# Index loop begun behind the state products, and x kept in DRAM while eight more value tiles use its room

## The chip, the cores and the metric

The program runs on one core of a Trainium2 chip. The metric is the device time of one execution in microseconds (us), lower is better. Three runs of the kernel before took 3232.5 to 3235.7 us, median 3232.77.

## The reference, cut to what matters

Two layers of a decoder trunk for a prompt of 1024 tokens and 32 sample tokens (8 sequences of 4), width 1024. One layer is

```
h = RMSNorm(x) * (1 + scale1) + shift1
P = h @ w_in                                    # columns for all mixers
A: sparse attention: an indexer (4 heads of 64, relu) scores all keys,
   the best k = 256 keys of each query are attended (sample tokens:
   4096 cached keys per sequence, found through a page table)
B: Mamba-2 scan: y = (states and inputs) ; rmsnorm(y * silu(z)); new states are outputs
C: trailing means of four widths, a small product, a scale
x = x + gate1 * (concat[A, B, C] @ w_out)
x = x + gate2 * SwiGLU(RMSNorm(x) * (1 + scale2) + shift2)
```

with, for a sample token of sequence b, the part that the change touches:

```
sc[t, s]  = sum_h w[t, h] * relu(q_idx[t, h] . k_idx[s])      # index loop: all 4096 cached keys
idx       = top 256 of sc[t]                                   # search
o         = softmax(q . k[idx]) @ v[idx]                       # sample attention
```

The kernel attends all cached keys with a mask in place of a gather of 256, so all key and value rows of the pages are read.

## The kernel before, in words

Activations lie with channels on the 128 partitions and the 1056 tokens (TOK: 1024 prompt, 32 sample) in the free direction: x is 8 tiles of 128x1056 at O_X, the tile that the trace calls "stream"; nearly everything else is in "arena"; raw weights are in "weights", their two parts in w_hi and w_lo. Five engines run hand-written programs that meet only at semaphores: PE (L828 on), ACT, DVE (L2051 on), POOL (indirect and other DMAs, L610 on) and SP (weights). Each engine executes its program in the order in which it is written, and that alone sets the order of the work. PE hands banks of PSUM to ACT through the ring `A` (banks 0 to 2) and to DVE through the ring `Dr` (banks 3 to 5); `open` waits until the bank's last content has been read, `wait_read` until banks have been read. Banks 6 and 7 (XB, YB) are used directly.

A layer goes through these stages (times of layer 0 / layer 1 in the profile):

1. w_in: 17 weight units, each split into hi and lo by ACT (L1610) and DVE (L2062) and used in three products per tile (L865). The scan of B runs between them. Near the end POOL writes the final state (p_ssm), then loads pool_w and the sample states.
2. Index part (306 to 407 / 1889 to 1982). Behind the transposed keys and the pooled means, the sample states are transposed (16 transposes, copied by ACT, L1820), then four state products (L1254; DVE forms the new states in L2522) alternate with prompt index tiles. `index_pairs` (PE L1247, ACT L1827, DVE L2496 and L2498) is one prompt index tile per head: 40 tiles in all, two per pair; ACT's relu result goes through a buffer of two, which DVE frees. Then come the state outputs (L1260 and L1263: 16 products with 8 columns and 4 small ones; DVE `sample_outputs`, L2342, and the product with silu(z), L2529), `queries_placed` (L2448 to L2452: the sample's queries and index queries are laid out), and the scaling of the index head rows (L2535). Then the norm of the gated outputs: ACT squares two tiles (L1648), PE sums them over partitions in `norm_sums` (L847, 6 products with ones), ACT takes logarithm and exponential (`inverse_norm`, L1654 and L1655), DVE scales (`normed`, L2078).
   The index loop over g = 0 to 7 follows. For each group g of 4 gathered tiles of cached index keys (POOL `index_rows`, L692; buffers for 12 tiles), `keys_in(g)` transposes them into two banks of A (copied by ACT, L1836) and two of Dr (copied by DVE, L2559), `products(g)` (L1296) multiplies them with the queries into XB or YB (relu by ACT, L1849), then 4 tiles of `index_pairs`, and for every second g `contract` (L1273; DVE `scored`, L2553). DVE also turns the prompt's scores into sortable integers (`sortable`, L2544 and L2545). A fence (DVE L763 behind L2574) ends the part.
3. Search of the thresholds: 32 passes of counting (DVE L2596, ACT L1870) while PE computes key logits of the sample (POOL gathers 32 key tiles, L723) and modulations with w_ada (SP L548).
4. Prompt attention (2147 to 2297 in layer 1), then a fence (`ended(..., 8)`).
5. Sample values: for two halves gq of the sequences and four page parts oc, PE transposes probabilities (`turn`) and multiplies with four value tiles (`weigh`, L1484). Value tiles are gathered by POOL (L723), 128 rows of 4 KB each, into 16 buffers (O_KV): tiles 0 to 3 once the masks of the search are negated (`neg_ready`), 4 to 7 during prompt attention, 8 to 15 behind the fence, and 16 to 31 in buffers that `weigh` has used.
6. Output projection (774 to 890 / 2346 to 2462): 24 weight units of w_out, three DMAs each (SP `unit`, L537), two raw buffers; a unit's DMAs are issued when the unit two before it has been split. The first two are issued when the first half gq of the sample values is done. DVE adds each result to x (`residual_part` in `finished`, L2813).
7. SwiGLU.

The lines that the steps of the prediction touch:

```
for n in range(K_TILES):                       # POOL, values before the change
    if n < 4:     pool.wait_ge(neg_ready, l * 7 + 7)
    elif n < 8:   pool.wait_ge(heads_read, l * 8 + MASK_USED[n - 4])
    elif n < 16:  passed(pool, l, 8)
    else:         pool.wait_ge(s_kv_used, l * 64 + (8 + K_TILES) + n - 15)
```

## Time and profile before

| | us |
|---|---|
| median of 3 runs | 3232.77 |
| profiled execution, device time | 3237.91 |
| its span, first to last instruction | 3235.7 |
| PE busy | 3019.1 (93%) |
| DVE busy | 1621.5 (50%) |
| ACT busy | 1316.2 (41%) |
| PE lines L865 and L882 on the chain that ended last | 44% + 10% of the span |
| DMA of cache_v on that chain | 1% |
| mean granted clock of TensorE | 0.965 of full speed |

The profiled execution ran some 5 us longer than the median of the runs; its span leaves 2.2 us around it. PE's busy share is a mean over stages. In the w_in, SwiGLU and output stages PE runs without a gap; the index part, the search, prompt attention and the sample values are where it waits, for DVE, for ACT or for gathers. A change in those stages has to be read from their own rows.

### The profile page before, as it was taken

The numbers are of one execution on the slowest core, as the hardware profiler recorded it, in microseconds if no ns is written. First come the engines' busy times: TensorE is split into PE (matmuls) and PEld (weight loads), VectorE is DVE, ScalarE is ACT, GpSimd is POOL, SyncE is SP. The second block draws the span as 40 slices with busy tenths as digits, with TensorE's granted clock in tenths as the row PEclk, the third lists the DMA queues.
The fourth block names the chain that finished last, engine by engine and source line by source line (L and its number), as shares of the span: only waits on it lengthen the run. The fifth ranks groups of instructions, "written<-read, shape, count | busy, mean of one in ns | idle before, by whom it ended". The sixth has DMA issues, their size and how long they took to land.

```text
span 3235.7 us, 56230 instructions
## 1 busy us (share of the span) xinstructions
PE 3019.1 (93%) x20197; PEld 2642.6 (82%) x20197; DVE 1621.5 (50%) x3515; ACT 1316.2 (41%) x2376; POOL 263.8 (8%) x334
## 2 busy tenths in 40 slices
PE   7999978888999999999989998889799999999998
PEld 5898433557999999999989963346599999999998
DVE  5565799764722322322566569987374222222234
ACT  4433588564622122122444246866454221211234
POOL 1012321012000000000000133100300000000000
PEclk8999899989999999999999998999899999999999
DMA  6622365016311111111332335620642111111124
GB/s 202 161 67 71 102 234 183 1 54 226 113 46 44 47 48 47 48 46 45 109 94 55 70 95 167 210 90 2 222 131 66 45 47 45 45 46 48 47 74 139
DMA packets 356490, 293.59 MB, mean 91 GB/s; under 512 B 85288, under 2 KB 319206, under 8 KB 356024
## 3 DMA queue, kind: packets, MB, share of 16 engines
q1 hardware_dynamic: 325036, 186.21, 19.8%
q0 software_dynamic: 31152, 104.76, 10.3%
q8 instruction: 112, 1.84, 0.2%
q14 instruction: 82, 0.67, 0.1%
q10 hardware_dynamic: 108, 0.11, 0.0%
HBM read 273.33 MB, written 9.78 MB: 87 GB/s over the span
## 4 chain that ended last, share of the span: by engine, by line
PE 63%; DVE 7%; issue 3%; ACT 2%; DMA 1%; POOL 0%; DVEq 0%; SPq 0%; ACTq 0%; POOLq 0%
PE bank L865 44%; PE bank L882 10%; PE bank L839 3%; DVE arena L2596 2%; PE bank L1421 1%; PE bank L1395 1%; DMA arena<-in_cache_v,page_idx 1%; PE bank L923 1%; ACT arena L1870 1%; DVE w_lo L2062 1%; PE bank L1247 1%; PE bank L1484 0%; DVE arena L2087 0%; PE bank L1355 0%; POOL arena L723 0%
## 5 line engine op out<-in xcount | busy, mean ns | idle before, releaser
L865 PE MATMUL bank<-h_hi,w_hi 128*128 128x352 f32 x2736 | 891.1, 326 | 11.7 <-DVE arena L2216 7.2
L865 PE MATMUL bank<-h_lo,w_hi 128*128 128x352 f32 x2736 | 879.2, 321 | 0.0
L865 PE MATMUL bank<-h_hi,w_lo 128*128 128x352 f32 x2736 | 878.7, 321 | 0.0
L2062 DVE TENSOR_TENSOR w_lo<-weights,w_hi 128x1024 fp32r<-128x1024 f32 x250 | 306.3, 1225 | 639.1 <-ACT w_hi L1610 632.1
L865 PEld LDWEIGHTS bank<-h_hi,w_hi 128*128 128x128 f32 x2736 | 515.5, 188 | 17.1 <-issue 13.6
L865 PEld LDWEIGHTS bank<-h_lo,w_hi 128*128 128x128 f32 x2736 | 516.2, 189 | 0.3
L865 PEld LDWEIGHTS bank<-h_hi,w_lo 128*128 128x128 f32 x2736 | 514.8, 188 | 0.0
L1610 ACT ACTIVATE w_hi<-weights 128x1024 fp32r<-128x1024 f32 x250 | 264.0, 1056 | 445.6 <-PE bank L865 294.5
L839 PEld LDWEIGHTS bank<-arena 128*128 128x128 f32 (+2 forms) x1717 | 202.9, 150 | 158.7 <-issue 98.5
L839 PE MATMUL bank<-arena 128*128 128x128 f32 (+2 forms) x1717 | 274.4, 293 | 42.1 <-ACT arena L1907 15.8
L882 PE MATMUL bank<-g_hi,w_hi 128*128 128x352 f32 (+2 forms) x768 | 255.8, 333 | 16.9 <-DVE g_lo L2109 6.9
L882 PE MATMUL bank<-g_lo,w_hi 128*128 128x352 f32 (+2 forms) x768 | 250.0, 325 | 0.0
L882 PE MATMUL bank<-g_hi,w_lo 128*128 128x352 f32 (+2 forms) x768 | 249.9, 325 | 0.0
L2813 DVE SCALAR_TENSOR_TENSOR stream<-bank,arena,stream 128x352 f32<-128x352 f32 (+3 forms) x192 | 109.8, 572 | 258.2 <-PE bank L865 200.1
L1969 ACT ACTIVATE g_hi<-arena 128x352 f32 (+1 forms) x132 | 65.8, 498 | 401.1 <-DVEq L2860 401.1
L2859 DVE TENSOR_TENSOR arena<-arena,bank 128x352 f32<-128x352 f32 x132 | 68.8, 521 | 313.2 <-PE bank L865 311.6
L2596 DVE TENSOR_SCALAR_CACHE_REDUCE arena<-arena,srch 128x1056 bf16<-128x1056 int16 (+7 forms) x256 | 213.0, 884 | 11.0 <-DVE srch L2633 10.2
L865 PE MATMUL bank<-g_hi,w_hi 128*128 128x352 f32 x672 | 216.7, 323 | 0.0
L865 PE MATMUL bank<-g_lo,w_hi 128*128 128x352 f32 x672 | 215.3, 320 | 0.0
L865 PE MATMUL bank<-g_hi,w_lo 128*128 128x352 f32 x672 | 215.1, 320 | 0.0
L1870 ACT ACTIVATE arena<-arena,srch 128x1024 bf16<-128x1024 int16 (+5 forms) x192 | 197.4, 1031 | 31.9 <-DVEq L2634 11.2
L1964 ACT ACTIVATE arena<-bank 128x352 f32<-128x352 f32 x132 | 61.4, 465 | 320.6 <-PE bank L865 311.0
(394 smaller groups left out, 4369.3 us busy)
## 6 DMA issues: line engine op xcount, KB each, us to landing
arena<-in_w_ada SPq DMA_DIRECT2D x96, 512.0 KB, 4.5
weights<-in_w_down SPq DMA_DIRECT2D x48, 512.0 KB, 4.0
weights<-in_w_gate SPq DMA_DIRECT2D x44, 512.0 KB
weights<-in_w_up SPq DMA_DIRECT2D x44, 512.0 KB, 3.8
weights<-in_w_in SPq DMA_DIRECT2D x66, 256.0 KB, 3.8
weights<-in_w_down SPq DMA_DIRECT2D x32, 448.0 KB, 3.7
weights<-in_w_out SPq DMA_DIRECT2D x96, 128.0 KB, 2.9
weights<-in_w_out SPq DMA_DIRECT2D x48, 256.0 KB, 3.1
```

The costliest lines, as they stand in the source:

```text
L839: return pe.transpose(out, in_, C("ident", n, 0, 0, n))
L865: mm = pe.matmul(bank[:, 0:TC], wt[:, w], xt[:, x], start=(k + m == 0), stop=(k == n_k - 1 and m == 2))
L882: mm = pe.matmul(bank[:, 0:wide], wt[:, w], xt[:, x], start=(k + m == 0), stop=(k == KD - 1 and m == 2))
L923: mm = pe.matmul(banks[u][2][:, 0:TC], wt[:, w], xt[:, x], start=(k + m == 0), stop=(k == KD - 1 and m == 2))
L1610: act.activation(w_hi[:, w], S(O_W + n % 2 * UNIT, UNIT), ACT.Copy).then_inc(unit_hi, 1)
L1870: act.activation(junk, digits(j, i), ACT.Sign, bias=srch[:, 0, j:j + 1], scale=-1.0, accum_out=counted(j, i)).then_inc(sign_counted, 1)
L1964: A.done(act.activation(S(R(16, c * TC), TC), bank[:, 0:TC], ACT.Silu), wait=True)
L1969: act.activation(g_hi[:, bass.ds(slot * TOK + c * TC, TC)], S(R(17, c * TC), TC), ACT.Copy).then_inc(tile_hi, 1)
L2062: dve.tensor_tensor(w_lo[:, w], S(O_W + n % 2 * UNIT, UNIT), w_hi[:, w].bitcast(F32), ALU.subtract).then_inc(unit_lo, 1)
L2596: ins = dve.tensor_scalar(junk, digits(j, i), cand[:, j:j + 1], None, ALU.is_lt, ALU.add, accum_out=S(M_RAW, 1) if j == 6 else counted(j, i))
L2813: ins = dve.scalar_tensor_tensor(out=x, in0=bank[:, 0:w], scalar=S(O_MOD + 9 * (gate + j), 1), in1=x, op0=ALU.mult, op1=ALU.add)
L2859: read(dve.tensor_tensor(S(R(17, c * TC), TC), S(R(16, c * TC), TC), bank[:, 0:TC], ALU.mult))
```

## The change: what it does

Index part. `queries_placed` and the scaling of the index rows move ahead of the state products (and the rows are scaled in place in O_IDX; a copy of silu(z)'s sample columns is kept in O_ZS). The index loop starts right behind the last state product: keys of group 0 and 1, product 0, and only then the state outputs, in four pieces with two pairs of small index tiles among them. The gated product and the norm move into the loop: squares in ACT's turn g = 2, one sum of the two square tiles on DVE in g = 3 (so that PE has 3 products with ones in place of 6), PE's `gated_sums` in g = 4, `normed` in DVE's g = 5. POOL gathers a further group of index keys when DVE has seen the last transposes of the group (s_kidx_free), no longer when the product has been made.

Values. Behind p_ssm, POOL writes x to DRAM in three chunks of tokens (x_kept). The room of x then takes value tiles 0 to 7 as soon as the key gathers are through; tiles 8 to 11 wait as 0 to 3 did, 12 to 15 as 4 to 7 did, 16 to 23 for the fence, 24 to 31 for `weigh`. SP reads x back in three chunks of 128 x 8 x 352 elements (1.44 MB): ahead of unit 2, of unit 8 and of unit 10 of w_out, each only issued once tiles 0 to 7 have been used. DVE waits for chunk c before its first sum into it.

The diff, cut to its core:

```diff
-        O_KV += [R(17, 1024 * n) for n in range(4)]
+        O_KV += [R(17, 1024 * n) for n in range(4)] + [O_X + 1024 * n for n in range(8)]
...
+        x_kept = nc.dram_tensor("x_kept", (P, KD, TOK), F32, kind="Internal").ap()
+        def x_chunk(c):
+            return V(O_X + c * TC, [[TOK, KD], [1, TC]]), x_kept[:, :, c * TC:c * TC + TC]
+        def value_buffer(n):
+            return 16 + n if n < 8 else (n - 8) % 16
+        def values_signal(n):
+            return s_values[value_buffer(n) // 4]
...
# SP
-                for n in [*range(KD)] * 3:
+                for u in range(3 * KD):
+                    if u in (2, KD, KD + 2):
+                        c = (2, KD, KD + 2).index(u)
+                        sp.wait_ge(s_kv_used, l * 64 + 8 + K_TILES + 8)
+                        settle(sp)
+                        sp.dma_start(*x_chunk(c)).then_inc(s_xin[c], 16)
+                    n = u % KD
...
# POOL
+                for c in range(3):
+                    pool.dma_start(*x_chunk(c)[::-1]).then_inc(s_xout, 16)
...
-                        pool.wait_ge(rows_ready, l * 2 + 1)
+                        pool.wait_ge(states_set, l + 1)
...
-                        pool.wait_ge(s_kidx_used, l * 32 + 4 * (n // 4 - 3 if n > 12 else 1))
+                        pool.wait_ge(s_kidx_free, l * 32 + 4 * (n // 4 - 2))
...
-                    if n < 4:
+                    if n < 8:
+                        pool.wait_ge(s_xout, (l + 1) * 3 * 16)
+                    elif n < 12:
                         pool.wait_ge(neg_ready, l * 7 + 7)
-                    elif n < 8:
-                        pool.wait_ge(heads_read, l * 8 + MASK_USED[n - 4])
                     elif n < 16:
+                        pool.wait_ge(heads_read, l * 8 + MASK_USED[n - 12])
+                    elif n < 24:
                         passed(pool, l, 8)
                     else:
                         pool.wait_ge(s_kv_used, l * 64 + (8 + K_TILES) + n - 15)
-                    rows_of(v_rows, n % 16, n // 16, n // 4 % 4, n % 4)
+                    rows_of(v_rows, value_buffer(n), values_signal(n), n // 16, n // 4 % 4, n % 4)
...
# PE
+                def outputs_among_pairs(first):
+                    pe.wait_ge(chunk_mid, l * CHUNKS + CHUNKS)
+                    bank = Dr.open()
+                    for u in range(2):
+                        state_outputs(bank, u, 0, NB // 2)
+                        index_pairs(first + u, first + u + 1)
+                        mm = state_outputs(bank, u, NB // 2, NB)
+                    Dr.close(mm)
+                def gated_sums():
+                    banks = [A.open() for c in range(3)]
+                    pe.wait_ge(sq_summed, l + 1)
+                    for c in range(3):
+                        A.close(pe.matmul(banks[c][:, 0:TC], C("ones"), S(O_SSQ[0] + c * TC, TC), start=True, stop=True))
...
-                norm_sums(l, l * 2, 2, lambda k: O_SSQ[k])
+                pe.wait_ge(queries_set, l + 1)
                 for g in range(1, 2 * OCT + 1):
                     if g < 2 * OCT:
                         keys_in(g)
                     products(g - 1)
-                    if g < 2 * OCT:
+                    if g == 1:
+                        outputs_among_pairs(6)
+                    elif g < 2 * OCT:
                         index_pairs(4 + 2 * g, 6 + 2 * g)
+                    if g == 4:
+                        gated_sums()
...
# ACT
-                act.wait_ge(rows_ready, l * 2 + 1)
-                act.wait_ge(s_ptail, (l + 1) * N_TAIL * 16)
-                squares(2, lambda k: H(4 + k), lambda k: O_SSQ[k])
-                inverse_norm(O_SSQ[1], 256)
                 for g in range(2 * OCT):
                     if g < 2 * OCT - 1:
                         keys_out(g + 1)
                         index_pairs(6 + 2 * g, 8 + 2 * g)
+                    if g == 2:
+                        act.wait_ge(outputs_set, l + 1)
+                        act.wait_ge(s_ptail, (l + 1) * N_TAIL * 16)
+                        squares(2, lambda k: H(4 + k), lambda k: O_SSQ[k])
+                    if g == 3:
+                        inverse_norm(O_SSQ[1], 256)
...
# DVE, in the loop
                     if g == 1:
+                        outputs_gated()
+                    if g == 3:
+                        dve.wait_ge(sq_ready, l * 2 + 2)
+                        dve.tensor_tensor(S(O_SSQ[0], TOK), S(O_SSQ[0], TOK), S(O_SSQ[1], TOK), ALU.add).then_inc(sq_summed, 1)
+                    if g == 5:
                         normed(l, 2, 2, lambda k: H(4 + k), lambda k: H(4 + k), O_SSQ[1], ...)
...
# DVE, output projection
+                    if j == 0:
+                        dve.wait_ge(s_xin[c], (l + 1) * 16)
+                        settle(dve)
                     finished(norm, c, j, 2 * KD)
```

How the instructions stand on PE, behind the last state product (L1254 before, L1273 in the changed kernel) of layer 1. REGISTER_ALU rows are bookkeeping of a ring; L839 (L868) is a transposition, L1247 (L1266) a prompt index tile. Before:

```order
L1260 MATMUL bank<-arena 128x2x4 x8
L1263 MATMUL bank<-arena 64x32 x2
...
L839 MATMUL bank<-arena 128x128 x4
L264 REGISTER_ALU
L1247 MATMUL bank<-arena 128x512
...
L839 MATMUL bank<-arena 128x32 x4
L264 REGISTER_ALU x3
L847 MATMUL bank<-arena 128x352 x6
...
L1296 MATMUL bank<-weights,arena 32x512 x4
```

Of the change:

```order
L1266 MATMUL bank<-arena 128x512
L264 REGISTER_ALU
L868 MATMUL bank<-arena 128x32 x4
L264 REGISTER_ALU
L868 MATMUL bank<-arena 128x128 x4
...
L1304 MATMUL bank<-weights,arena 32x512 x4
L264 REGISTER_ALU
L1311 MATMUL bank<-arena 128x2x4 x4
L264 REGISTER_ALU
L1266 MATMUL bank<-arena 128x128
...
L1311 MATMUL bank<-arena 128x2x4 x4
L1315 MATMUL bank<-arena 64x32 x2
```

The first product with cached index keys (L1296, now L1304) stood behind the state outputs and the norm sums and now stands ahead of the state outputs (L1311), and no products with ones are left there.

On POOL in layer 1, around the key and value gathers (L723, now L750), before:

```order
L623 DMA out_p_ssm<-arena 128x128 x2
L677 DMA arena<-in_pool_w 64x64 x4
L682 DMA weights<-in_state_ssm 128x8x128 x2
...
L723 DMA arena<-in_cache_k,page_idx 128x1024 x32
L723 DMA arena<-in_cache_v,page_idx 128x1024 x32
```

Of the change:

```order
L648 DMA out_p_ssm<-arena 128x128 x2
L700 DMA x_kept<-stream 1024x1x352 x3
L704 DMA arena<-in_pool_w 64x64 x4
L709 DMA weights<-in_state_ssm 128x8x128 x2
...
L750 DMA arena<-in_cache_k,page_idx 128x1024 x32
L750 DMA stream<-in_cache_v,page_idx 128x1024 x8
L750 DMA arena<-in_cache_v,page_idx 128x1024 x24
```

Eight of the 32 value tiles now go to the room of x ("stream"), right behind the key tiles, and x goes out ahead of pool_w.

On SP, around units 7 and 8 of w_out (two loads of 64 partitions and one of 128 each), of the change:

```order
L556 DMA weights<-in_w_out 64x4x128 x2
L556 DMA weights<-in_w_out 128x4x128
L622 DMA stream<-x_kept 128x8x352
L553 REGISTER_ALU
L556 DMA weights<-in_w_out 64x4x128 x2
L556 DMA weights<-in_w_out 128x4x128
```

Before, only the loads of w_out and their bookkeeping stood there; the load of x now stands between two units.

## Rows read from the trace of the kernel before

**Rows 1.** Timeline of PE, layer 1, values (start us, us, what).
```profile
2311.41 1.95 PE L1484 MATMUL bank<-arena 128*32 128x128 f32 x64
...
2321.72 1.09 PE L839 MATMUL bank<-arena,weights 128*128 128x128 f32 x8
...
2337.54 3.51 PE L1484 MATMUL bank<-arena 128*32 128x128 f32 x64 [2.98 <-DMA arena<-in_cache_v,page_idx]
```

**Rows 2.** Timeline of PE, layer 0, sample values.
```profile
738.91 1.95 PE L1484 MATMUL bank<-arena 128*32 128x128 f32 x64
...
766.48 2.97 PE L1484 MATMUL bank<-arena 128*32 128x128 f32 x64 [4.24 <-DMA arena<-in_cache_v,page_idx]
```

**Rows 3.** Timeline of POOL, layer 1: first and last of 24 gathers.
```profile
2297.65 0.93 POOL L723 DMA_INDIRECT arena<-in_cache_v,page_idx  x1 [17.79 <-ACT arena L765]
...
2326.20 0.93 POOL L723 DMA_INDIRECT arena<-in_cache_v,page_idx  x1 [0.30 <-issue]
```

**Rows 4.** Source view of L723, all key and value gathers.
```profile
DMA to landing us min/median/max: 4.0/6.1/11.7
```

**Rows 5.** DMA view, 725 to 767 us, and its w_out loads.
```profile
DMA packets 5604, 13.70 MB, mean 326 GB/s; under 512 B 480, under 2 KB 2528, under 8 KB 5600
...
weights<-in_w_out SPq DMA_DIRECT2D x4, 128.0 KB, 17.9
```

**Rows 6.** The page, part 6: the small loads of w_out, whole run.
```profile
weights<-in_w_out SPq DMA_DIRECT2D x96, 128.0 KB, 2.9
```

**Rows 7.** Timelines of SP and ACT, output projection of layer 0.
```profile
790.19 1.90 SPq L537 DMA_DIRECT2D weights<-in_w_out  x3
...
795.41 1.06 ACT L1610 ACTIVATE w_hi<-weights 128x1024 fp32r<-128x1024 f32 x1 [1.68 <-PE bank L882]
```

**Rows 8.** Timeline of DVE, layer 1, index part.
```profile
1894.90 2.36 DVE L2515 TENSOR_TENSOR arena<-arena 128x1024 f32<-128x1024 f32 x2 [0.24 <-DVE arena L2510]
1900.52 1.12 DVE L2522 SCALAR_TENSOR_TENSOR arena<-weights,arena,bank 128x128 f32<-128x128 f32 x4 [3.25 <-PE bank L1254]
...
1911.93 0.48 DVE L2448 MEMSET arena<- 128x512 f32 x1 [0.18 <-DVE arena L2503]
...
1930.85 1.29 DVE L2559 COPY weights<-bank 128x512 f32<-128x512 f32 x2 [7.65 <-PE bank L839]
...
1935.99 2.67 DVE L2078 SCALAR_TENSOR_TENSOR arena<-arena 128x1056 f32<-128x1056 f32 x2
1938.70 0.69 DVE L2559 COPY weights<-bank 128x512 f32<-128x512 f32 x1
...
1981.79 0.20 DVE L2574 TENSOR_TENSOR arena<-bank,arena 32x32 f32<-32x32 f32 x1
```

**Rows 9.** Windows: PE, PEld, DVE, ACT, POOL busy, PEclk, DMA, GB/s.
```profile
1913.00:1919.00 6.00, 6.00 (x21) 3.86 (x20) 4.87 (x20) 2.12 (x4) 1.26 (x1) 0.62 0.24 76
```

**Rows 10.** Timeline of PE, layer 1, index part.
```profile
1909.48 2.50 PE L1260 MATMUL bank<-arena 128*128 128x8 f32 x16
...
1912.27 3.67 PE L839 MATMUL bank<-arena 128*128 128x128 f32 x16
...
1923.70 5.80 PE L847 MATMUL bank<-arena 128*128 128x352 f32 x12 [3.74 <-ACT arena L1648]
```

**Rows 11.** DMA view of 770 to 860 us (output projection of layer 0).
```profile
q1 hardware_dynamic: 22512, 11.01, 43.3%
```

**Rows 12.** Timeline of DVE, layer 0, the same part.
```profile
314.59 2.36 DVE L2515 TENSOR_TENSOR arena<-arena 128x1024 f32<-128x1024 f32 x2 [0.24 <-DVE arena L2510]
...
361.65 0.69 DVE L2559 COPY weights<-bank 128x512 f32<-128x512 f32 x1
...
406.78 0.20 DVE L2574 TENSOR_TENSOR arena<-bank,arena 32x32 f32<-32x32 f32 x1
```

**Rows 13.** Timeline of ACT, layer 1: squares and logarithm of the norm.
```profile
1922.48 2.06 ACT L1648 ACTIVATE arena<-arena 128x1056 f32<-128x1056 f32 x2 [0.18 <-ACT weights L1827]
...
1928.36 1.74 ACT L1654 ACTIVATE arena<-bank,arena 128x352 f32<-128x352 f32 x3 [2.53 <-PE bank L847]
```

84 lines of the change are left out of this document (42 added, 42 removed).

## The prediction

> **What bounds the kernel now.** I read the granted clock and the page first: PE is busy 93% of the span, and L865 and L882, the weight products, hold over half of the chain of waits. The change touches none of these; it touches three short stages in each layer, so I then read their timelines.
>
> Sample values. PE's timeline shows the last `weigh` waiting for a gather in both layers [rows 1, 2]. All 24 gathers behind the fence leave POOL in 28.6 us [rows 3], a gather alone lands in 4.0 us [rows 4], yet the last tile is there only 39.9 us after the first was issued: the DMA engines bound it, with 13.70 MB in 42 us [rows 5]. A w_out load issued among the gathers took 17.9 us to land where 2.9 is usual [rows 5, 6].
>
> Output projection. PE runs without a gap; the reader should see the margin of the weights: a unit's three loads begin at 790.19 and its split at 795.41 [rows 7], 5.2 us later, of which the last load's issue (1.3) and landing (2.9) [rows 6] use 4.2.
>
> Index part. DVE waits 3.25 us for the first state product and 7.65 us while squares, sums and logarithm run [rows 8]; behind its third pair of copies (1938.70) it hardly waits. PE meanwhile falls to the lower of its two clocks: the granted clock is 0.62 of full in 1913 to 1919 [rows 9], the mean of stretches at 1.2 and 2.4 GHz, and 16 transposes take 3.67 us [rows 10], where 8 take 1.09 in the values stage [rows 1].
>
> **The change part by part.**
>
> Values. Tiles 0 to 15 are now there before the fence or soon; 16 to 23 go out behind it, 24 to 31 when the third `weigh` of the first half is done: 2311.41 + 1.95 = 2313.4, and 740.9 in layer 0 [rows 1, 2]. The pace before was (39.9 - 4.0) / 23 = 1.56 us a tile, unit loads included [rows 1, 3, 4]. Eight tiles then land by 2313.4 + 4.0 + 7 x 1.56 = 2328.3, and by 755.8. PE could be there at 2321.72 + 1.09 + 1.95 + 1.09 + 1.95 + 0.3 = 2328.1 [rows 1], so both limits meet, and more early tiles would win nothing. The last `weigh` starts 9.2 us earlier than 2337.54 and 10.7 earlier than 766.48. It ran at the low clock (3.51 and 2.97 against 1.95 us); without the long wait I count half of that, 1.3 us. Together **-21 us**. Ends: -24 (all of the clock, and faster landing); -11, if the first chunk of x is served in the middle of these tiles (below).
>
> Reading x back. A chunk is 1.44 MB in pieces of 1408 bytes. The trace has no such load; the nearest rows are pieces of 512 bytes, 11.01 MB in 43.3% of 90 us, 282 GB/s [rows 11], and gathers of 4 KB at 326 GB/s [rows 5]: 5.1 or 4.4 us. I take 4.8, between them. Chunk 0 is issued behind the first two units while sample values still run, and must be there only at the first sum into x, some 10 us after the last gather: hidden. Chunk 1 is issued right behind unit 7's loads, 1.9 us after their start. A unit's data occupy the engines for 1.8 us (22 units in 43.3% of 90 us [rows 11]), so they are free at about 3.4, and the chunk fills them until 8.2. Unit 8's loads, issued at 3.9, land near 10.6 instead of 8.1; its split was due at 3.9 + 5.2 = 9.1 [rows 7]. PE waits 1.6 us. Unit 9 recovers most, chunk 2 stands ahead of unit 10: 0.7 more. Two layers: **+4.6 us**; 3 and 6 at the two rates, and nothing excludes a load of twice the length, 24.
> The Trainium skill (DMA: Bandwidth & Descriptors, Queues, rings and completion order) says that each DMA engine consumes a queue's descriptors in ring order, which speaks against this placing: a unit can't overtake the chunk. My sum agrees, without needing it, since the transfer time alone gives the delay.
>
> Writing x, 4.3 MB, stands on POOL's queue ahead of pool_w and of state loads needed tens of us later, beside w_in units that each serve 11 us of products: nothing; if its cover went, 3 x 4.8 us per layer. The eight early gathers run beside the last passes of the search, where one w_ada load is in flight: nothing, at most 2 us.
>
> Index part. I step through the three engines with the durations of the rows, counting from the end of L2515 (1897.26 and 316.95 [rows 8, 12]). Before, DVE's third pair of copies began 41.4 us (layer 0: 44.7) later, and the part ended at 84.7 (90.0).
> Now DVE first places queries and scales rows: copies and scaling take 5.0 us with their waits (the block began at 1911.93 before), so the state products on DVE begin at 5.0 instead of 3.3 and are through at 15.6; the wait of 3.25 us is filled. PE's transposes of group 0 wait for banks until 12.4. Then with the clock full, and in brackets with it low: group 0 in at 15.0 (15.3), prompt tiles 17.8 (18.9), group 1 in at 21.4 (23.9), first product 22.4 (25.9), state outputs, 2.5 us per half with a mixed clock [rows 10], with four small tiles 28.0 (35.0), DVE's third copies at 29.7 (37.5). I take the middle, 33.6: before, low clock ruled the same transposes [rows 9], but the wait in front of the squares is gone. So 7.8 and 11.1 us are won up to there.
> What follows took 43.3 us in layer 1 [rows 8]. Added on DVE: `normed`, 2.7 [rows 8], and the sum of the squares, 1.3 (as one of its tiles). Added waits: DVE waits 1.5 for the first tiles behind the state outputs; 1.4 for the squares, which ACT can start only behind the relus of turn 2 and which take 2.06 [rows 13]; and 3.8 in turns 4 and 5. There PE opens all three banks of ring A, so it waits until DVE has taken two tiles of turn 4; behind it ACT's three logarithms (1.74 [rows 13]), two table loads and the exponential stand ahead of the next key copies, which PE and then DVE await. 0.8 more for a restart at the low clock. Sum 43.3 + 4.0 + 7.5 = 54.8; the part ends at 88.4. Layer 0 -1.6, layer 1 +3.7: **+2 us**. Ends: clock full throughout, 83.7, -7; low until behind the state outputs, 93, +11.
> SP's and POOL's place there: index gathers start at about 14.6 instead of 35.8 and run ahead of PE throughout; POOL's 1.3 us for the states' output stays in front of them.
>
> Sum: -21 + 4.6 + 2 = -14.3 us. The profiled execution (3237.91, span 3235.7) would read 3223.6; it ran 5 us above the median of the runs, so against 3232.77 the forecast is **3218.5 us**.
>
> **The rivals.**
> 1. *The low clock rules the index part.* State outputs have 8 columns each and kept PE busy without keeping its clock up: it was down right behind them [rows 9]. Now they follow transposes instead of standing ahead of a dense run (L847, 5.8 us [rows 10]) that raised the clock again. +11 instead of +2: total -5, 3227.5. For it: rows 9; against: the loop's later turns ran at full clock. The Trainium skill (TensorE: Matmul & The Clock Gate, HAM oscillation) says that the slow clock is the default and that work in bursts with waits between restarts slow each time; by that this rival would hold. 22%.
> 2. *The index part wins as drawn*: clock full, -7 instead of +2: total -23, 3209.5. 16%.
> 3. *Reading x back starves the weights* (slower). One mechanism: chunks 1 and 2 in front of units 8 and 10. The change turns slower by over 6.5 us when the four waits cost 21 us more than I count, 5.2 each, so if a chunk takes 10 us instead of 4.8 (144 GB/s): about 3241, at twice that far more. Against: both near rates are twice as high; for: short pieces at a stride, read and written nowhere else in this kernel. 9%.
> 4. *The gain in the values is half*: SP's loads are served in larger shares than one piece for one piece, so units 0 and 1 and chunk 0 (4.8 us a layer) go through ahead of the last tiles: -11 instead of -21, total -4, 3228.5. Against: the 17.9 us of a w_out load beside gathers [rows 5] says that gathers take the larger share. The Trainium skill (DMA: Bandwidth & Descriptors, Queues, rings and completion order) has the engines alternate between queues packet by packet, with several descriptors in one; by it SP's short pieces would go in groups, and this rival would hold. 11%.
> That the early tiles don't arrive early (x's writing late) would give the same as 4; I see no reason.
>
> **How the numbers follow.** Forecast 42%. The range from 3206 to 3234 takes in rivals 1, 2 and 4 and the bounds of each term, and leaves out most of 3 and corners of the others. A measurement here tells 0.2%, 6.5 us, from no change. Faster: forecast 41, rival 2 16, half of rival 1 11, a third of rival 4 4: 72%. Slower: rival 3 and what of 1 and 4 adds up: 10%. Same: 18%.
>
> **What would show it.** Last `weigh` at about 23 us instead of 40 behind the first gather after the fence, with PE waiting under 1 us; one wait of 1 to 2 us for w_hi or w_lo at unit 8, a shorter one at unit 10; DVE's third copies 30 to 37 us behind the products with silu(z), the part's fence at 84 to 93; a DVE wait of some 3 us in turn 5. I am wrong if DVE waits elsewhere for over 3 us, if PE waits over 3 us at units 8 or 10, or if the search or w_in grows by more than 2 us.

## The result and the profile after

The changed kernel takes 3245.36 us (median of 9 runs, 3241.16 to 3252.17) against 3233.26 us (10 runs, 3230.42 to 3241.14): ratio 1.0037, 95% interval 1.0026 to 1.0047. It is 12 us slower, where 3218.5 was forecast with 3206 to 3234 as the range. The profiled executions have spans of 3242.1 and 3235.7 us: the one of before lies 4.7 us above its median, that of the change 1.5 below, so the differences of stages below account for some 6 of the 12 us.

I cut both spans at the same events. "Index" runs from the end of the products with silu(z) to the end of the last index sum, "values" from the first gather behind the fence to PE's first product of the output projection, "projection" from there to SP's first load of w_gate, all as layer 0 / layer 1, in us. "Search" is what lies between index and values: the search and prompt attention together.

| kernel | index | search | values | last weigh behind the first gather | projection |
|---|---|---|---|---|---|
| before | 90.0 / 84.7 | 319.1 / 315.7 | 48.5 / 48.1 | 40.4 / 39.9 | 88.9 / 89.7 |
| changed | 86.5 / 87.9 | 316.1 / 315.8 | 44.8 / 43.6 | 36.3 / 35.6 | 96.5 / 93.9 |

So the values stage won 8.2 us, where 21 was forecast; the output projections lost 11.9, where 4.6 was forecast.

**Values.** PE's timeline of the changed kernel, layer 1: start, duration, line, what, and in brackets the idle time with what ended it. It answers to [rows 1].

```profile
2317.78 1.95 PE L1523 MATMUL bank<-arena 128*32 128x128 f32 x64
...
2339.51 2.86 PE L1523 MATMUL bank<-arena 128*32 128x128 f32 x64 [2.52 <-DMA arena<-in_cache_v,page_idx]
```

The last weigh still waits for its tile and, at 2.86 us against 1.95, still runs mostly at the low clock. POOL's timeline of layer 0 shows the eighth gather behind the fence, then a pause of 7 us until the third weigh is done, then eight more:

```profile
732.04 0.94 POOL L750 DMA_INDIRECT arena<-in_cache_v,page_idx  x1 [0.30 <-issue]
740.04 0.94 POOL L750 DMA_INDIRECT arena<-in_cache_v,page_idx  x1 [7.06 <-PE bank L1523]
741.28 0.94 POOL L750 DMA_INDIRECT arena<-in_cache_v,page_idx  x1 [0.30 <-issue]
...
748.72 0.94 POOL L750 DMA_INDIRECT arena<-in_cache_v,page_idx  x1 [0.30 <-issue]
```

The DMA view of 741 to 756 us (packets, queues, then issues with KB each and median us to landing) shows what runs beside them:

```profile
DMA packets 2621, 4.62 MB, mean 308 GB/s; under 512 B 182, under 2 KB 1685, under 8 KB 2620
...
q0 software_dynamic: 1045, 3.83, 73.0%
q1 hardware_dynamic: 1575, 0.77, 19.4%
...
stream<-x_kept SPq DMA_DIRECT2D x1, 1408.0 KB, 16.9
weights<-in_w_out SPq DMA_DIRECT2D x4, 128.0 KB, 9.0
weights<-in_w_out SPq DMA_DIRECT2D x2, 256.0 KB, 13.3
```

The gathers (q0, 4.19 MB in all) share the engines with two units of w_out (q1, 1.05 MB). The first chunk of x has been issued at 746.7, but none of its bytes move in this stretch: q1's 1575 packets are 490 bytes on average, which are the pieces of 512 bytes of w_out, and not those of 1408 bytes of the chunk. The last gather was issued at 748.72, and the weigh that needs it starts at 759.66.

**Projection.** PE's and ACT's timelines, layer 0, and SP's:

```profile
805.20 0.66 PE L901 MATMUL bank<-g_hi,w_hi 128*128 128x352 f32 x1 [3.76 <-DVE g_lo L2150]
```

```profile
794.01 1.06 ACT L1649 ACTIVATE w_hi<-weights 128x1024 fp32r<-128x1024 f32 x1 [1.69 <-PE bank L901]
...
801.86 1.06 ACT L1649 ACTIVATE w_hi<-weights 128x1024 fp32r<-128x1024 f32 x1 [5.72 <-DMA weights<-in_w_out]
```

```profile
790.85 0.55 SPq L622 DMA_DIRECT2D stream<-x_kept  x1
792.62 5.71 SPq L556 DMA_DIRECT2D weights<-in_w_out  x6
798.45 0.99 SPq L622 DMA_DIRECT2D stream<-x_kept  x1
```

ACT has idled 5.72 us ahead of unit 8's split, where 1.68 was usual, so the unit came 4.0 us late; PE stands 3.76 us. SP's rows say how the transfers stood: the second chunk at 790.85, all loads of units 8 and 9 from 792.62 on, the third chunk at 798.45, before unit 8 had landed. The source view of the loads of x gives 8.1 us as the shortest and 9.2 as the median from issue to landing:

```profile
DMA to landing us min/median/max: 8.1/9.2/16.9
```

The DMA views of 793 to 796.5 us and of 797 to 801 us, the packets and then the one queue that moved nearly all of them, show what the engines moved in that time:

```profile
DMA packets 844, 1.19 MB, mean 339 GB/s; under 512 B 1, under 2 KB 844, under 8 KB 844
...
q1 hardware_dynamic: 844, 1.19, 98.9%
```

```profile
DMA packets 1782, 0.91 MB, mean 228 GB/s; under 512 B 79, under 2 KB 1782, under 8 KB 1782
...
q1 hardware_dynamic: 1782, 0.91, 121.4%
```

In the first stretch the packets are 1410 bytes on average, so the queue moves the second chunk alone, and at 339 GB/s it is not slow. In the second they are 511 bytes: now units 8 and 9 move, both issued by then, at 228 GB/s, though the share, over 100%, says that the engines are never free. The 1.05 MB of two units take 4.6 us at that rate. (In layer 1 it is the same: 341 GB/s in 2372 to 2374, 217 GB/s in 2377 to 2380.)

The windows of 788 to 818 us (busy us of PE, weight loads, DVE, ACT and POOL, each with its count, then granted clock, DMA share and GB/s) show the second half of the loss. [Rows 9] is such a row of before.

```profile
788.00:798.00 10.00, 10.00 (x65) 10.00 (x64) 8.39 (x12) 4.79 (x8) 0.00 (x0) 1.00 0.82 249
798.00:808.00 10.00, 6.24 (x31) 5.96 (x30) 4.22 (x6) 4.21 (x6) 0.00 (x0) 0.82 1.01 270
808.00:818.00 10.00, 10.00 (x51) 9.57 (x51) 2.60 (x4) 5.22 (x8) 0.00 (x0) 0.84 0.24 72
```

PE is busy all through 808 to 818, and yet makes 51 products where it makes 65 at full clock: 14 x 0.154 us = 2.2 us. The stretch before it lost (65 - 31) x 0.154 = 5.2 us, of which 3.76 are the wait. In layer 0 the wait cost about twice its own length, and the lower of the two clocks (a mean of 0.82 and 0.84 here) is the other half. In layer 1 PE waits 3.30 us at unit 8, the clock is 0.94 and 0.89 in 2376 to 2396, and the projection is 4.2 us longer. At unit 10 PE does not wait in either layer.

**Writing x.** ACT's own DMA issues and PE, layer 0, first of the kernel before, then of the changed one:

```profile
254.29 0.46 ACT L1775 ACTIVATE arena<-bank 128x352 f32<-128x352 f32 x1 [1.73 <-PE bank L865]
254.37 2.79 ACTq L1757 DMA_DIRECT2D out_s_conv<-arena  x8
257.19 0.29 ACTq L1758 DMA_DIRECT2D out_p_conv<-arena  x1
258.11 0.47 ACT L1775 ACTIVATE arena<-bank 128x352 f32<-128x352 f32 x1 [3.35 <-PE bank L865]
```

```profile
256.48 0.47 ACT L1814 ACTIVATE arena<-bank 128x352 f32<-128x352 f32 x1 [1.73 <-PE bank L884]
256.56 8.26 ACTq L1796 DMA_DIRECT2D out_s_conv<-arena  x8
264.84 1.11 ACTq L1797 DMA_DIRECT2D out_p_conv<-arena  x1
266.27 0.46 ACT L1814 ACTIVATE arena<-bank 128x352 f32<-128x352 f32 x1 [9.33 <-issue]
```

```profile
253.00 2.66 POOL L700 DMA_DIRECT2D x_kept<-stream  x3
```

```profile
266.79 0.43 PE L884 MATMUL bank<-h_hi,w_hi 128*128 128x352 f32 x1 [2.72 <-ACT arena L1814]
```

ACT issues the same nine outputs of the convolution state in 9.4 us instead of 3.1, because POOL has issued three writes of x (1.44 MB each) 3.6 us ahead; run 6 below tests this. ACT comes back late to the banks, PE waits 2.72 us. In layer 1 ACT's issues are as slow (8.36 us), but PE's next wait for it falls into its slack: the stretch from p_ssm to the gated products is 64.7 us with and without the writing.

**Index part.** DVE's timeline, layer 1, answering to [rows 8]:

```profile
1897.94 2.36 DVE L2556 TENSOR_TENSOR arena<-arena 128x1024 f32<-128x1024 f32 x2 [0.24 <-DVE arena L2551]
...
1930.95 1.29 DVE L2608 COPY weights<-bank 128x512 f32<-128x512 f32 x2 [1.24 <-PE bank L868]
...
1943.49 1.26 DVE L2617 TENSOR_TENSOR arena<-arena 128x1056 f32<-128x1056 f32 x1 [1.38 <-ACT arena L1687]
...
1956.31 0.69 DVE L2608 COPY weights<-bank 128x512 f32<-128x512 f32 x1 [2.85 <-PE bank L868]
...
1963.02 2.67 DVE L2119 SCALAR_TENSOR_TENSOR arena<-arena 128x1056 f32<-128x1056 f32 x2
...
1987.99 0.20 DVE L2628 TENSOR_TENSOR arena<-bank,arena 32x32 f32<-32x32 f32 x1
```

The third copies begin 30.7 us behind the products with silu(z) (1900.30), where 41.4 stood before and 33.6 was forecast. The rest takes 57.2 us instead of 43.3 (forecast 54.8); its longest wait, 2.85 us at 1956.31, is the one forecast for turns 4 and 5.

### The profile page after: what moved, and what is told of

It is laid out like the page before. It is cut to its first block, busy times and chain, and to the rows that moved or that the text cites. A ratio compares the mean times of both kernels' runs of the same rounds, so it can differ in the third digit from the quotient of the medians.

```text
span 3242.1 us, 56240 instructions
## 1 busy us (share of the span) xinstructions
PE 3020.9 (93%) x20185; PEld 2643.1 (82%) x20185; DVE 1623.3 (50%) x3519; ACT 1314.8 (41%) x2376; POOL 269.3 (8%) x340
## 4 chain that ended last, share of the span: by engine, by line
PE 62%; DVE 7%; issue 3%; ACT 2%; DMA 1%; POOL 0%; DVEq 0%; SPq 0%; ACTq 0%; POOLq 0%
PE bank L884 44%; PE bank L901 11%; PE bank L868 2%; DVE arena L2650 2%; PE bank L1461 1%; PE bank L1435 1%; ACT arena L1911 1%; DMA arena<-in_cache_v,page_idx 1%; PE bank L942 1%; DVE w_lo L2103 1%; DMA weights<-in_w_out 0%; ACT w_hi L1649 0%; PE bank L1523 0%; PE bank L1395 0%; DVE arena L2128 0%
## 5 line engine op out<-in xcount | busy, mean ns | idle before, releaser
L884 PEld LDWEIGHTS bank<-h_hi,w_hi 128*128 128x128 f32 x2736 | 516.1, 189 | 20.1 <-issue 13.6
L868 PEld LDWEIGHTS bank<-arena 128*128 128x128 f32 (+2 forms) x1717 | 203.0, 150 | 166.4 <-issue 95.8
L868 PE MATMUL bank<-arena 128*128 128x128 f32 (+2 forms) x1717 | 274.7, 293 | 49.4 <-ACT arena L1948 15.8
```

The lines of the kernel that those rows point to most:

```text
L868: return pe.transpose(out, in_, C("ident", n, 0, 0, n))
L884: mm = pe.matmul(bank[:, 0:TC], wt[:, w], xt[:, x], start=(k + m == 0), stop=(k == n_k - 1 and m == 2))
```

## The experiments

Every ratio is against the kernel before, run beside the kernel in question. The medians of the kernel before in these groups of runs are 3232.4 to 3233.9 us, so times of different groups are comparable to 1 or 2 us only.

**1. The value part alone.** The kernel before with these parts of the change, and none of the others:

```diff
+        O_KV += [R(17, 1024 * n) for n in range(4)] + [O_X + 1024 * n for n in range(8)]
+        x_kept = nc.dram_tensor("x_kept", (P, KD, TOK), F32, kind="Internal").ap()
+                        sp.dma_start(*x_chunk(c)).then_inc(s_xin[c], 16)
+                    pool.dma_start(*x_chunk(c)[::-1]).then_inc(s_xout, 16)
```

> The kernel before with the value tiles and the writing and reading back of x alone; its index part is the old one. Theory (x costs more than the early tiles win): the span shows two waits of PE of 3 to 4 us in the output projections, 3 us lost behind the writing of x in layer 0, and a values stage only some 4 us shorter per layer; time 3240 to 3246 against 3233 before. Rival (the index part eats the gain): this kernel keeps most of the gain that I forecast for the values and reads at 3225 or below.

3238.37 us, ratio 1.0016 (1.0007 to 1.0025). Values 44.1 / 44.2, projection 97.2 / 96.7, and the stretch with the writing of x is 5.2 us longer in layer 0. PE waits 4.7 us at unit 8 in both layers (3 to 4 expected). The time lies a little below the range that I gave; the rival, 3225 or below, is out, for this part alone makes the kernel slower.

**2. The index part alone**, the other parts of the change:

```diff
+                        outputs_among_pairs(6)
+                        gated_sums()
+                        pool.wait_ge(s_kidx_free, l * 32 + 4 * (n // 4 - 2))
-                norm_sums(l, l * 2, 2, lambda k: O_SSQ[k])
```

> The kernel before with the index loop begun early alone; x stays in SBUF. Theory: the index part is worth nothing in sum (layer 0 wins 3 us, layer 1 loses 3 us), 3230 to 3236. Rival (the index part is what makes the change slow, through the low clock behind the state outputs): 3240 or more.

3236.09 us, ratio 1.0015 (1.0006 to 1.0024), index 87.2 / 90.1. The time is at the upper edge of what the theory gave: in layer 1 the loop loses over 5 us, and in layer 0 it wins next to nothing. (The other profiles with the old index part, runs 1, 8, 9 and 10, show 84.7 to 88.2 in layer 0 and 84.4 or 84.5 in layer 1, so the 90.0 of the profile of before was a long one.) Both parts lose, some 5 us each, and together they come near the 12 us of the change.

**3. No transfer of x.** Left out: x is not written and not read back, so the projection adds to value tiles.

```diff
-                        sp.dma_start(*x_chunk(c)).then_inc(s_xin[c], 16)
-                for c in range(3):
-                    pool.dma_start(*x_chunk(c)[::-1]).then_inc(s_xout, 16)
...
-                        dve.wait_ge(s_xin[c], (l + 1) * 16)
```

> The changed kernel without any transfer of x: it is neither written to DRAM nor read back, and DVE waits for no chunk, so the output projection adds to values in place of x; all else stands. Theory: the waits in the output projection (3 to 4 us each, and some us at the lower clock behind them), the 3 us in layer 0's w_in stage and about 4 us per layer at the last value tiles go: 3217 to 3225. Rival (the new order of gathers is slow by itself, x has little to do with it): 3235 or more.

3228.38 us, ratio 0.9989 (0.9980 to 0.9998), 17 us below the changed kernel. The projection is back at 89.9 / 89.8, the stretch with the writing too. But the value stage is as it was, 45.0 / 44.0, with the last weigh at 36.4 / 35.7: x's bytes hold up nothing there. This part of the theory fell, and the time is above the range that I gave for it. The rival, 3235 or more, is out.

**4. x read back in tiles.**

```diff
-                    if u in (2, KD, KD + 2):
-                        c = (2, KD, KD + 2).index(u)
+                    if u == 2:
...
-                        sp.dma_start(*x_chunk(c)).then_inc(s_xin[c], 16)
+                        sp.dma_start(*x_chunk(0)).then_inc(s_xin[0], 16)
+                    for c, k in [(1, k) for k in range(KD) if max(k, 2) == u] + [(2, u - KD)] * (KD <= u < 2 * KD):
+                        dst, src = x_chunk(c)
+                        sp.dma_start(V(O_X + c * TC + TOK * k, [[1, TC]]), src[:, k]).then_inc(s_xin[c], 16)
```

> The changed kernel with chunks 1 and 2 of x read back as 16 loads of one tile (180 KB) each, spread ahead of units 2 to 7 and 8 to 15 of w_out. Theory (the units behind a whole chunk are late because the chunk fills the queue for 8 us): no wait of PE over 1 us in the output projection, and no low clock behind it; 10 to 13 us less than the changed kernel, 3232 to 3236. Rival (the bytes themselves are too much for the stage): several small waits instead, less than 5 us won.

3230.47 us, ratio 0.9985 (0.9974 to 0.9996), 15 us below the changed kernel where 10 to 13 were expected, projection 89.8 / 89.7: the same bytes, and nothing of the loss is left. The two projections give 11 of the 15 us; in this profile search is also 5 us shorter in sum, one of its levels (run 8). The source view of these small loads:

```profile
DMA to landing us min/median/max: 2.8/3.1/14.4
```

A tile of 180 KB lands in 3.1 us (median), and PE waits for no unit of w_out. The run makes the pieces smaller and also spreads them over 14 units; it does not tell which of the two is needed.

**5. The first chunk late.** SP waits for the last value tile ahead of chunk 0.

```diff
                         sp.wait_ge(s_kv_used, l * 64 + 8 + K_TILES + 8)
+                        sp.wait_ge(values_signal(K_TILES - 1), (2 * l + 2) * 64)
```

> The changed kernel with chunk 0 of x read only when the last value tiles have landed. Theory (chunk 0 shares the DMA engines with value tiles 24 to 31): the last weigh starts 3 to 4 us earlier in each layer, nothing else moves, 6 to 8 us less than the changed kernel, about 3238. Rival (the last tiles are late because POOL issues them late and one after the other): under 2 us.

3247.71 us, ratio 1.0046 (1.0033 to 1.0060): no gain where 6 to 8 us were expected, last weigh at 36.0 / 35.9. PE's row, layer 0 (the gathers began at 724.91):

```profile
760.89 3.17 PE L1524 MATMUL bank<-arena 128*32 128x128 f32 x64 [3.26 <-DMA arena<-in_cache_v,page_idx]
```

Together with run 3, and with the packets of 741 to 756 us above, this rules out the chunk as what holds the last tiles.

**6. x written later**, behind the first load of the SSM states on POOL.

```diff
-                for c in range(3):
-                    pool.dma_start(*x_chunk(c)[::-1]).then_inc(s_xout, 16)
                 pool.wait_ge(pool_clear, l + 1)
...
+                    if half == 0:
+                        for c in range(3):
+                            pool.dma_start(*x_chunk(c)[::-1]).then_inc(s_xout, 16)
```

> The changed kernel with the writing of x moved on POOL behind the first load of the SSM states, so that it no longer stands beside ACT's outputs of the convolution state. Theory: ACT's nine DMA issues take 3 us again in place of 9, PE's wait of 2.7 us in layer 0 goes, 2 to 4 us less than the changed kernel; in layer 1 nothing. Rival: the writing delays w_in units wherever it stands, no gain.

3239.16 us, ratio 1.0024 (1.0015 to 1.0033), 6 us below the changed kernel. By the ratios it is 4 us, give or take 4, so it can't be told from the 2 to 4 us expected. ACT's issues, layer 0, take their old time:

```profile
254.25 2.77 ACTq L1797 DMA_DIRECT2D out_s_conv<-arena  x8
257.06 0.29 ACTq L1798 DMA_DIRECT2D out_p_conv<-arena  x1
```

The stretch behind p_ssm is 67.3 us as in the kernel before (68.9 in the changed kernel; 72.5, 69.0, 70.7 and 70.4 in runs 1, 4, 5 and 11, which write x early too). So early writing costs 3 us there on average, and in layer 1 nothing. The rest of the 6 us has no place in the traces: in this profile search is 3.3 us longer than in the changed kernel.

**7. All three** edits, of 4, 5 and 6.

> The changed kernel with all three: x read back in paced tiles, chunk 0 late, x written later. Theory: the gains add up, 18 to 23 us less than the changed kernel, 3222 to 3227, so below the kernel before. Rival (they overlap): above 3230.

3227.83 us, ratio 0.9986 (0.9972 to 1.0000), 17.5 us below the changed kernel, just under the expected 18 to 23.

**8. All three with the old index part**, the edits of 4, 5 and 6 put into run 1's kernel.

> As the run with all three, but with the index part of the kernel before. Theory (the index part is neutral): within 4 us of the run with all three. Rival: over 6 us on either side of it.

3226.07 us, ratio 0.9984 (0.9975 to 0.9993). Index 88.2 / 84.5 against 87.2 / 90.4 in run 7. The median is only 1.8 us lower, within the 4 us of the theory, for search took 316.1 / 315.9 here and 313.5 / 313.5 there. That stage has such levels (about 313.5, 316 and 319 to 320) in runs with either index part, so a difference of some 2 to 5 us between two runs can be its doing. The index part costs 4.8 us in run 2 (1.9 to 7.8) and 1.8 us here: near nothing or a small loss, not the gain that it was drawn for.

**9 and 10. Another order of tiles, and units held back.** Both start from run 8. In run 9 the early tiles are 8 to 15, so that the old buffers come free with the first two weighs and POOL has no pause; the order of the gathers and what they wait for follow (not shown). In run 10 SP also holds the first units of w_out (the last two lines of the diff).

```diff
-            return 16 + n if n < 8 else (n - 8) % 16
+            return n if n < 8 else n + 8 if n < 16 else n - 8 if n < 24 else n - 24
...
+                    if u == 0:
+                        sp.wait_ge(values_signal(K_TILES - 1), (2 * l + 2) * 64)
```

> The run with all three and the old index part, with the order of the value tiles changed: the eight early ones in the room of x are now tiles 8 to 15, tiles 0 to 7 use the old buffers, and 24 to 31 can follow as soon as the first two weigh steps are done, so POOL issues 16 gathers without a gap. There the last weigh starts 36.4 us behind the fence's first gather, though no byte of x is in flight. Theory (POOL's gap of 7 us leaves the DMA engines idle, and the last eight gathers with two units of w_out then need 19 us): last weigh at 33 to 34 us, 5 to 6 us less in all, about 3220. Rival (PE itself is not there earlier, or the gathers land at the same pace whenever they start): under 2 us.

> As the run before it, with the first two units of w_out issued only when the last value tile has landed, so that the gathers have the DMA engines to themselves. Theory (bytes bound the last tiles): the last tile is there before PE, its wait is under 1 us, and the units are still in time since DVE's parts of g take 5 us behind it: 0 to 3 us less than the run before it. Rival: unit 0 is late, PE's first product of the output projection waits 2 us or more longer.

Run 9: 3223.01 us, ratio 0.9959 (0.9942 to 0.9975). Values 41.2 / 42.3 are 3.5 and 2.2 us shorter than in run 8, as expected; the median is 3.1 us lower, where 5 to 6 were expected. PE begins the last weigh of layer 0 at 32.5 us, but halts in the middle of it for 1.66 us and resumes at 35.4 (layer 1: 33.3, 2.09, 36.2). Run 10: 3213.94 us, ratio 0.9938 (0.9921 to 0.9956), values 38.2 / 38.3, last weigh 31.6 in both layers. That is more than expected, 3.0 and 4.0 us in the values and 9 us in the median, where 0 to 3 were expected. The two kernels differ in those two lines alone. PE's last two weighs, layer 0, wait for no gather and run at full clock; the first product of the projection waits no longer than before:

```profile
742.72 1.95 PE L1517 MATMUL bank<-arena 128*32 128x128 f32 x64
...
744.82 1.95 PE L1517 MATMUL bank<-arena 128*32 128x128 f32 x64
...
751.50 0.63 PE L916 MATMUL bank<-g_hi,w_hi 128*128 128x352 f32 x1 [3.41 <-DVE g_lo L2142]
```

This is the fastest kernel of the study, 0.6% faster than before.

**11. The units held back in the changed kernel**, with its own order of tiles.

```diff
                 for u in range(3 * KD):
+                    if u == 0:
+                        sp.wait_ge(values_signal(K_TILES - 1), (2 * l + 2) * 64)
```

> The changed kernel with one wait more: SP issues the first two units of w_out, and with them everything behind, only when the last value tile has landed. Theory (value tiles 24 to 31 are late because 1.05 MB of w_out share the DMA engines with their 4.19 MB, and my pace of 1.56 us a tile held only 1/24 of these bytes per tile): the last weigh starts 2.5 to 3.5 us earlier than 36 us behind the fence's first gather, 5 to 7 us less than the changed kernel if chunk 0 and unit 0 are still in time. Rival (the tiles are late only because POOL issues them behind the third weigh): last weigh unchanged within 1 us, time unchanged or longer.

3237.43 us, ratio 1.0011 (0.9999 to 1.0023), 7.9 us below the changed kernel; last weigh at 32.0 / 31.9, 4.3 and 3.6 us earlier (2.5 to 3.5 expected), without a wait and at full clock:

```profile
755.95 1.95 PE L1525 MATMUL bank<-arena 128*32 128x128 f32 x64
...
764.58 0.63 PE L903 MATMUL bank<-g_hi,w_hi 128*128 128x352 f32 x1 [5.35 <-DVE g_lo L2152]
```

The wait holds back chunk 0 as well, which stands behind the units on SP; since run 5 held back chunk 0 alone and won nothing, it was the two units of w_out. POOL's pause is still there (the last gather leaves at 25.3 us), and with the units out of the way it does no harm; with them in the way, run 9 won 3.5 and 2.2 us by closing it. Unit 0 is now late by 1.7 us (5.35 against 3.6): here the last gather is issued 6.6 us later than in run 10 (25.3 against 18.6 us behind the fence's first).

**12. The index part without the norm.** Left out: squares, sums, logarithm, exponential and scaling, so B's outputs are not normalised.

```diff
-                        squares(2, lambda k: H(4 + k), lambda k: O_SSQ[k])
+                        act.sem_inc(sq_ready, 2)
...
-                        inverse_norm(O_SSQ[1], 256)
+                        act.sem_inc(rms_ready, 1)
...
-                    if g == 4:
-                        gated_sums()
```

> The run with the early index loop alone, without the norm of the gated outputs: squares, their sum, the products with ones, logarithm, exponential and the scaling are left out (the outputs of B are not normalised). Theory (PE opens all of ring A for the sums and waits for squares, then stands at the lower clock): the index part becomes 9 to 11 us shorter in each layer, of which 4 are DVE's own work. Rival (the waits come back as waits for DVE): 4 to 5 us.

3220.55 us, ratio 0.9953 (0.9936 to 0.9970). Index 75.8 / 77.8, that is 11.4 and 12.3 us less than run 2, of which 4.0 are DVE's work, a little more than the theory gave and far from the rival's 4 to 5 us. The rest are the products, ACT's part and the waits for them, which this run doesn't separate. Search took 319.2 / 319.2, 5.5 us longer than in run 2, which hides half of it in the time.

**13. The index part without the 16 narrow products** of the state outputs (left out: what the states add to B's sample outputs).

```diff
-                    for b in range(first, last):
-                        pe.matmul(B(bank, [[NS, 2], [1, NT]], 64 * u + NT * b), S(STT_S[b // 2] + 256 * (b % 2) + 128 * u, P),
...
```

> The run with the early index loop alone, without the 16 products of 8 columns that form the state outputs of the sample (the four small ones stay). They stand where the granted clock falls to 0.50. Theory (these narrow products cost the clock): the clock stays at full in that stretch, and the index part becomes more than their own 5.9 us shorter, 7 to 10 us. Rival (the clock falls for another reason there): their own time or less, 3 to 6 us, with the low stretch still there.

3231.09 us, ratio 0.9985 (0.9975 to 0.9995). Windows of layer 1, with the narrow products (run 2) and without:

```profile
1916.00:1924.00 8.00, 8.00 (x42) 7.05 (x45) 3.22 (x10) 2.35 (x5) 2.70 (x3) 0.50 0.51 144
```

```profile
1916.00:1924.00 8.00, 7.96 (x50) 4.61 (x48) 6.12 (x13) 6.09 (x12) 6.17 (x7) 1.00 0.72 195
```

The same time holds later products in the second kernel, which is ahead by then. But all its windows from 1892 to 1924, its four small products included, read 1.00, so the stretch at 0.50 (1.2 GHz) is tied to the narrow products. The index part is only 3.9 and 7.3 us shorter (83.3 / 82.8): on average their own 5.9 us, and the higher clock comes back as waits, with PE busy 68.0 us in 1892 to 1980 where it was 76.9. The theory is right on the clock and wrong on its price.

**14. The sums spread over three turns**, one bank of ring A each.

```diff
-                    if g == 4:
-                        gated_sums()
+                    if 4 <= g <= 6:
+                        gated_sum(g - 4)
...
-                    if g == 5:
+                    if g == 7:
                         normed(l, 2, 2, lambda k: H(4 + k), lambda k: H(4 + k), O_SSQ[1], ...)
```

> The run with the early index loop alone, with the three sums of the norm spread over PE's turns 4, 5 and 6, one bank of ring A each, and the scaling in DVE's turn 7. Theory (PE's wait at the sums comes from opening all three banks of ring A at once): PE's wait of 3.5 us there goes, and DVE's waits of turns 4 and 5 with it; the index part is 3 to 5 us shorter in each layer, the time at or below the kernel before. Rival (what costs is the work itself and ACT's chain): under 2 us, or longer for the added table loads.

3234.60 us, ratio 1.0004 (0.9992 to 1.0015), index 85.0 / 85.1, that is 2.2 and 4.9 us less than run 2; the time, 1.5 us less, is not clear of noise. This is PE's wait that went, in run 2:

```profile
1944.37 3.89 PE L1306 MATMUL bank<-arena 128*128 128x352 f32 x6 [3.53 <-ACT weights L1839]
```

In layer 1 the theory's range is met, in layer 0 the gain is below it. ACT's logarithms and DVE's scaling were spread with the sums, so the run shows that the bunching in turn 4 costs, and not that opening three banks is all of it. The index part is then level with the old one, not better.

## Why the prediction was wrong, by its own steps

1. **The term of -21 us for the values failed**, at the step "1.56 us a tile, unit loads included". That DMA transfers set the pace, and not PE, was read rightly. But the pace held 1.05 MB of w_out spread over 24 tiles; now both units fall among eight. Estimated by bytes, 4.19 + 1.05 MB at the 326 GB/s of [rows 5] are 16.1 us, and 4.0 for landing make 20.1; the trace has 19.6 and 19.0 from the first of the eight gathers to the last weigh, and my pace gave 14.9. Run 11 shows it: without the units and the chunk behind them the last weigh starts 4.3 and 3.6 us earlier, and in run 10, which differs from run 9 by the units alone, it starts at 31.6 and is not halted, where in run 9 it resumes at 35.4 and 36.2. (In run 11 the last weigh no longer waits and starts 15.3 us behind the first of the eight gathers, where the bytes would give 16.9, so this estimate is a little too high.) The third weigh was done 15.9 us behind the fence's first gather, as forecast (15.8). PE's own limit, which I put at 30.5 us, is 31.9. The 1.3 us of clock were not won either, since the wait was still there. Measured: -8.2. That the last weigh would start "at about 23 us" was a slip beside this: my own sum puts it at 39.9 - 9.2 = 30.7 us.
2. **Reading x back, +4.6 us, was mis-sized**; two profiled projections lost 11.9. The chunk was not slow: its bytes moved at 339 GB/s, where 4.8 us stand for 300, and the queue had moved nearly all of them by 797, 8.2 us behind the start of unit 7's loads (788.82), as I had summed. The 8.1 to 9.2 us from issue to landing contain unit 7's bytes ahead of it and the landing behind its own. The step that failed is the next one, unit 8's loads "land near 10.6 instead of 8.1": that is 2.4 us behind the chunk's last byte, and unit 8 was there only at 13.0 (its split starts at 801.86), 4.8 us behind it. Unit 8 did not move alone, as I had it, but together with unit 9: by 801 us 0.91 MB in small pieces had moved, where one unit is 0.52, and unit 8 had not landed. And they moved at 228 GB/s instead of the 282 of [rows 11]. So PE waited 3.76 and 3.30 us instead of 1.6, over the 3 us that I had set as a sign of being wrong. Why pieces of 512 bytes go slower here than [rows 11] has them stays open; those rows divide bytes by busy time in a stretch in which a unit mostly moved alone. The wait at unit 10, 0.7 us, did not come. And behind the wait PE ran at the lower clock, for as much again in layer 0, a term that I had not set at all. Every projection that keeps whole chunks is long: in five profiles (the changed kernel, runs 1, 5, 6 and 11) nine of ten are 6.6 to 8.3 us longer than before, the tenth (the changed kernel's layer 1) 4.2, about +14 for two layers. Run 4 shows that the bytes in sum are not the matter: the same bytes in small loads, spread out, cost nothing.
   The rule of the Trainium skill (DMA: Bandwidth & Descriptors, Queues, rings and completion order), that a queue's descriptors are consumed in order by each DMA engine, agrees with the packets here: unit 8's loads were issued from 792.62 on, and yet the packets of 793 to 796.5 are the chunk's.
3. **Writing x, "nothing", was wrong in layer 0**: 1.7 to 5.2 us between p_ssm and the index part in five profiles, 3 on average; with the writing moved (run 6) this is gone. I had asked what stands behind the writing on POOL's queue, and not what other engines issue beside it.
4. **The index part, +2 us**: its working held in kind. The head came out 3 us better than the middle I took, the tail 2.4 us worse, and the wait of 3.8 us in turns 4 and 5 is there (2.85 and 1.95 us in DVE's trace). The size may have been too kind by some 3 us: run 2 says +4.8 (1.9 to 7.8). In the profile of the changed kernel the two parts together are 0.3 us shorter than in that of before, and 2.7 longer than in run 1, so +2 is not refuted.
5. **The eight early gathers** beside the last passes of the search, "nothing, at most 2 us": no loss that stands out from the levels of that stage.

**The rivals.** The third, that reading x back starves the weights, is the one that came about in its place, a chunk in front of unit 8, and in its sign. Its mechanism, a chunk that takes twice as long, did not: the chunk moved at 339 GB/s, and the unit behind it was slow. Its price was not reached either, 21 us more than I count against some 9. I gave it 9% because both near rates looked twice as high, and the rates were right. What brought the sum over the line was that the gain in the values halved as well. The fourth rival came near in size (-11 against -8.2) and is half right in mechanism: the units do delay the last tiles, but the first chunk, by which it was priced, is cleared by runs 3 and 5 and by the packets. The first (low clock) is right that the narrow products bring the clock down (run 13), not that it rules the index part. The rule of the Trainium skill that it named (TensorE: Matmul & The Clock Gate, HAM oscillation), that work behind a wait for data starts slow again, agrees with the output projection of layer 0 too: 1.00 before the wait, 0.82 and 0.84 in the stretch with it and the one behind it.

The sum with these measured terms: -8 (values) + 14 (reading) + 3 (writing) + 5 (index) = +14, against +12 measured. The terms come from different runs, so that they meet so well is in part luck.

What stays open, besides the rate of 228 GB/s: why search and prompt attention come out at 313.5, 316 or 319 to 320 us. In the kernel before, layer 0 had a clock of 0.63 and 0.52 in 694 to 706 us where the changed kernel had 1.00 in its own prompt attention (691 to 703 us); no experiment was made on that.

## What to carry to other kernels

Price transfers by bytes within the stretch in which they now fall, not by a pace per item taken from a longer one, and list whatever else is issued there; holding back two loads that nobody needed yet won 8 and 9 us (runs 11 and 10). A load's price is not only its own time: count what the loads queued behind it need once they move together. In a stage whose loads have a margin of a microsecond, small loads spread over it cost nothing here where two large ones cost 4 to 8 us a layer (other places for the large ones were not tried); and count a stall of TensorE there up to twice, once as wait and once as lower clock. A large write on one engine's queue made another engine's DMA instructions slow to issue here, and its compute work stood behind them.

## What the hardware showed that was not expected

- Nine small output DMAs took ACT 3.1 us to issue, and 9.4 us while 4.3 MB issued by POOL were being written. ACT's next activation came only behind them.
- A wait of 3.76 us in a dense stretch of products was followed by a mean granted clock of 0.84 in a stretch of 10 us in which PE had no gap.
- With the DMA engines never free, loads in pieces of 1408 bytes moved at 339 GB/s and, right behind them, loads in pieces of 512 bytes at 228 GB/s.
- In a stretch of 8 us that begins behind the first of 16 products of 8 columns the granted clock was 0.50 (1.2 GHz) although PE was busy for 8.00 of 8 us; in the kernel without them it stayed at 1.00 up to 1924 us, with PE busy for 6.81 to 8.00 of each 8 us.
